# Loading an expert's up and gate matrices as single 4 MB transfers of 32 KB pieces

**Trace summary.** How to read it: one execution, slowest core, us unless ns; L and a number is a source line. 1 busy time by engine, 2 the same in 40 slices (tenths; PEclk the granted TensorE clock), 3 DMA queues, 4 the chain that set the end, 5 groups by cost and what they waited for, 6 DMA issues and landing times.

```text
span 1257.0 us, 17754 instructions
## 1 busy us (share of the span) xinstructions
PE 1155.7 (92%) x7400; PEld 566.7 (45%) x7400; DVE 330.3 (26%) x559; ACT 234.4 (19%) x381; POOL 116.3 (9%) x56
## 2 busy tenths in 40 slices
PE   4899999975999999999999999999999999999995
PEld 4889989974333333333333333333333333333332
DVE  3766865644111111111111111111111111111112
ACT  4565455323000100110010001010100100010001
POOL 3343443522000000000000000000000000000000
PEclk9999999995899999999999999999999999999998
DMA  7355446594699999999999999999999999999991
GB/s 251 103 165 167 134 135 198 168 386 204 275 426 428 429 427 427 430 427 428 429 427 429 429 428 429 429 428 429 428 428 429 427 429 430 428 428 428 428 429 57
DMA packets 69035, 447.42 MB, mean 356 GB/s; under 512 B 4193, under 2 KB 43445, under 8 KB 44437
## 3 DMA queue, kind: packets, MB, share of 16 engines
q1 hardware_dynamic: 67840, 444.87, 85.6%
q10 hardware_dynamic: 1173, 2.23, 0.5%
HBM read 446.04 MB, written 1.05 MB: 356 GB/s over the span
## 4 chain that ended last, share of the span: by engine, by line
issue 76%; PE 18%; DVE 3%; ACT 1%; DMA 1%; POOL 0%; DVEq 0%; ACTq 0%; POOLq 0%; SPq 0%
PE psum L374 13%; PE psum L386 2%; DVE work L796 1%; DMA ring<-in_w_in 1%; PE psum L479 1%; PE psum L421 1%; PE psum L418 0%; POOL h2b L1115 0%; ACT wH L638 0%; DVE normed L939 0%; PE psum L395 0%; DVE ph L802 0%; PE psum L433 0%; PE psum L446 0%; DVE work L801 0%
## 5 line engine op out<-in xcount | busy, mean ns | idle before, releaser
L516 PE MATMUL psum<-ring,work 128*64 128x512 f32 x3072 | 687.6, 597 | 40.8 <-DMA ring<-in_w_gate 25.6
L516 PEld LDWEIGHTS psum<-ring,work 128*64 128x64 f32 x3072 | 209.8, 137 | 495.6 <-issue 408.5
L996 DVE TENSOR_SCALAR work<-psum 128x512 f32<-128x512 f32 x32 | 22.1, 691 | 462.7 <-PE psum L516 462.7
L374 PE MATMUL psum<-hL,wH 128*128 128x256 f32 x400 | 116.3, 291 | 8.7 <-DVE hL L830 5.1
L755 ACT ACTIVATE work<-work 128x512 f32<-128x512 f32 x32 | 20.2, 630 | 550.3 <-DVE work L998 550.3
L374 PE MATMUL psum<-hH,wH 128*128 128x256 f32 x400 | 113.7, 284 | 0.0
L374 PE MATMUL psum<-hH,wL 128*128 128x256 f32 x400 | 113.7, 284 | 0.0
L1091 POOL TENSOR_TENSOR wL<-ring,wH 128x1024 fp32r<-128x1024 f32 x38 | 97.0, 2557 | 137.2 <-ACT wH L638 137.2
L998 DVE TENSOR_SCALAR work<-psum 128x512 f32<-128x512 f32 x32 | 22.1, 691 | 265.4 <-PE psum L516 265.4
L1081 POOL TENSOR_TENSOR small<-small,cst 128x2 f32<-128x2 f32 x3 | 2.1, 694 | 964.6 <-DVE small L789 964.6
L638 ACT CAST wH<-ring 128x1024 fp32r<-128x1024 f32 x76 | 76.8, 1048 | 49.1 <-PE psum L374 35.7
(11 more groups left out here) (161 smaller groups left out, 810.2 us busy)
## 6 DMA issues: line engine op xcount, KB each, us to landing
ring<-in_w_up SPq DMA_DIRECT2D x64, 2048.0 KB, 32.4
ring<-in_w_gate SPq DMA_DIRECT2D x64, 2048.0 KB, 34.3
ring<-in_w_down SPq DMA_DIRECT2D x64, 2048.0 KB, 35.6
ring<-in_w_in SPq DMA_DIRECT2D x26, 1024.0 KB, 5.0
ring<-in_w_conv_o SPq DMA_DIRECT2D x4, 1024.0 KB, 5.0
ring<-in_w_attn_o SPq DMA_DIRECT2D x4, 1024.0 KB, 5.7
ring<-in_w_out SPq DMA_DIRECT2D x4, 1024.0 KB, 5.1
xres<-in_x SPq DMA_DIRECT2D x1, 1024.0 KB, 7.3
```

The source lines that it names most:

```text
L374: mm = pe.matmul(bank(b, m * T, T), w[:, par, m, k, :], x[:, k, :], start=(k == 0 and x is low), stop=(k == KB - 1 and w is wL))
L516: mm = pe.matmul(psum[64 * h:64 * h + 64, b, :], src[:, k, :], w[:, k2, h * 512:(h + 1) * 512], start=(bias is None and k == 0), stop=(k = ...
L996: v.tensor_scalar(uc, psum[:, 4, :], LIMIT, -LIMIT, ALU.min, ALU.max)
```

**Old kernel.**

- median of 3 runs: 1262.36 us (1259.81 to 1262.89)
- the profiled execution: 1258.83 us, span 1257.0 us
- PE busy: 1155.7 us (92%), 7400 matmuls
- DVE, ACT, POOL busy: 26%, 19%, 9%
- DMA queue of SP: 67,840 packets, 444.87 MB, 85.6% of 16 engines' span
- matmuls with expert weights (L516): 687.6 us busy in 3072 instructions

**Task.**

```python
def expert_block(args):
    xblk, e = args
    g = xblk @ w_gate[e] + b_gate[e]
    u = xblk @ w_up[e] + b_up[e]
    g = jnp.minimum(g, SWIGLU_LIMIT)
    u = jnp.clip(u, -SWIGLU_LIMIT, SWIGLU_LIMIT)
    a = g * jax.nn.sigmoid(SWIGLU_ALPHA * g) * (u + 1.0)
    return a @ w_down[e] + b_down[e]
```

**Patch.** w_up and w_gate of an expert are each moved by one transfer of 4 MB into two neighbouring slots. A partition's part is one run of 32 KB, where two transfers moved 16 KB each. w_down stays at two transfers of 2 MB. To make the two slots of every pair neighbours in rising order, `PHYS` swaps the slots of halves 4 and 5. SP waits for both slots of a pair ahead of the one transfer: the loop over `h` calls `wait` twice, and `wait` leaves out the earlier count, which the later one contains. PE waits once for a whole w_up or w_gate, ahead of its first matmul, and still for each half of w_down. `uses` gives the semaphore value to wait for: the slots of odd halves are now counted up only by w_down, once in four experts.

```diff
-PHYS = [2, 3, 4, 5, 1, 0, 6, 7]
+PHYS = [2, 3, 4, 5, 0, 1, 6, 7]
...
-        experts = [A[n].rearrange("l e (p h r) n -> (l e) p h r n", p=P, r=RUN) for n in ("w_up", "w_gate")]
+        experts = [A[n].rearrange("l e (p r) n -> (l e) p r n", p=P) for n in ("w_up", "w_gate")]
...
             def load_expert(e, c, wait):
-                for r in range(EP):
+                for m in range(2):
+                    pair = [phys((c * EP + m * RUNS + h) % RING) for h in range(RUNS)]
+                    for h in range(RUNS):
+                        wait(m * RUNS + h, pair[h])
+                    src = experts[m][bass.ds(e, 1), :, :, :]
+                    sp.dma_start(ring[:, pair[0]:pair[-1] + 1, :].rearrange("p s n -> p (s n)"),
+                                 src.rearrange("a p r n -> p (a r n)")).then_inc(slot_full[pair[0]], 16)
+                for h in range(RUNS):
+                    r = 2 * RUNS + h
                     s = phys((c * EP + r) % RING)
                     wait(r, s)
-                    src = experts[r // RUNS][bass.ds(e, 1), :, r % RUNS, :, :]
+                    src = experts[2][bass.ds(e, 1), :, h, :, :]
                     sp.dma_start(ring[:, s, :], src.rearrange("a p r n -> p (a r n)")).then_inc(slot_full[s], 16)
...
                         if not (first and p < RING):
-                            sp.wait_ge(weights_used, it * (UNROLL * EP) + (p + 1 - RING))
+                            if r not in (0, RUNS):
+                                sp.wait_ge(weights_used, it * (UNROLL * EP) + (p + 1 - RING))
...
                     s = phys((c * EP + r) % RING)
-                    pe.wait_ge(slot_full[s], uses(c * EP + r))
+                    if r in (0, RUNS) or r >= 2 * RUNS:
+                        pe.wait_ge(slot_full[s], uses(c * EP + r))
...
                 def uses(p):
+                    if p % 2:
+                        return it * 16 + 16
                     return it * (16 * UNROLL * EP // RING) + 16 * (p // RING + 1)
```

More of the change, by code:

```diff
@@ L598, in uses @@
                     def uses(p):
-                        return j * 16 + 16 * (NE * EP // RING + 1)
+                        return j * 16 + 16 * ((NE // UNROLL if p % 2 else NE * EP // RING) + 1)
                     gather(j + (NE + 1))
```

**Predicted.** PE bounds early, the DMA once the ring's reserve is gone, near 705 us before the change. Terms +3.43 + 0.1 - 4.5 + 3.44 = +2.5 us on the median 1262.36 give 1264.9 us; range 1260.5 to 1269.5.

**Outcome.** Run time stayed within half a per cent, up by 0.21%.

The changed kernel takes 1264.89 us (median of 19 runs, 1261.07 to 1266.13), the kernel before 1261.53 us in the same runs. The ratio is 1.0021 with a 95% interval of 1.0013 to 1.0028, so +2.7 us: slower by a hair, within 0.3%. The means lie 2.7 us apart and the medians 3.4, because the executions of each kernel form two groups some 3 us apart (before, 8 near 1259.5 and 11 near 1262.5; after, 7 near 1261.7 and 12 near 1265.2) and a median moves with the mix. The forecast was +2.5 us and 1264.9.

A forecast was written before the change was run, and what follows sets the result against it.

The forecast's parts named there:

- Which resource bounds, and when: Expert loop: PE bounds early, the DMA late; in the changed kernel PE waits on w_gate from near 640 us.
- Restart, +3.4: First load into freed slots must wait for both, with the queue empty: 327.21 us instead of 323.78, +3.43 us.
- The second gap, +0.1: Load of w_up of expert 2 waits for both down slots of expert 0; queue runs dry slightly longer, +0.1 us.
- The bytes, -4.5: Restart to last w_gate landing: 61 matrices, each 9 packets fewer an engine at 8.2 ns, save 4.5 us.
- Case A: Rival: larger pieces save nothing, the rest stays; +7.0 us, 1269.4 us; chance 0.18.
- Cases B and C: Rivals: B, queue runs dry at paired releases, 1267.4 us, chance 0.10; C, 4 MB loads stream faster, 1256.2 us, 0.07.
- The tail, +3.4: After the last w_gate landing all 32 matmuls follow, not 16: +3.44 us; in steady turns the later finish costs nothing.
- PE's waits: Steady experts: PE waits for w_gate once, about 1.5 us, where it waited 1.48 us in two parts.
- Costed at nothing: Swapped w_down slots of expert 0: first half issued at 271.1 us instead of 258.49, covered by queued work; no cost.

The follow-up runs named there:

- the kernel with one split load: Changed kernel with only w_gate of expert 1 loaded as two halves again; ratio to the kernel before 1.0018.
- the two experiments: Changed kernel with 4 MB loads into slots that don't touch, 1.0057; kernel before with w_up and w_gate in 4 KB pieces, 1.0212; both ratios to the kernel before.
- the kernel with slots apart: Changed kernel with the slots of each pair not adjacent, so 32 KB lands as two 16 KB pieces; ratio to the kernel before 1.0057.
- the tail experiment: Changed kernel with only w_gate of the last expert loaded as two halves, a wait for each; ratio to the kernel before 1.0012.
- the bias experiment: Changed kernel with each 4 KB bias row written as 16 separate pieces of 256 bytes over 16 DMA engines; ratio to the kernel before 1.0049.

**Why the prediction was right.**

**Which resource bounds, and when:** right. PE runs unbroken at first, and the first wait on w_gate (0.40 us) comes at 635.03; near 640 was forecast.

**Restart, +3.4:** measured +3.49, and shown by taking it away (-3.3 us). **The second gap, +0.1:** too small to be read by itself; but the queue's margin of some 0.2 us at expert 2 is shown by the kernel with one split load, where the whole 3.4 us come back there.

**The bytes, -4.5:** measured -4.36 together with the gap. The chosen 8.2 ns a packet lay between bounds of 4.5 and 12. The change itself gives (4.36 + 0.1) / 549 = 8.1 ns, the two experiments 9.8 and 9.3. The three come together at 9.1, 9.8 and 9.3 ns if only the 61 x 8 pieces are counted and not the 61 completions; and the kernel with slots apart, which has the fewer completions alone, gained nothing by them (903.02 against 902.60 us). So the term was made of a ninth packet that shows no saving and a price somewhat too low, which cancel, and the agreement to 0.1 us is partly luck. Case A, no saving, is ruled out: the same transfers with 16 KB pieces are 4.8 us slower. That speaks against taking the Trainium skill's rule of 128 partitions and 1 MiB a transfer (DMA: Bandwidth & Descriptors, section Rules for kernel authors) as the end of what can be gained: with both met, the step from 16 to 32 KB a piece still gave 0.5% of the transfer time. Cases B and C did not occur: a dry queue would show as in the kernel with one split load, with windows of 5 us at 329 and 249 GB/s, and from 350 to 1220 us the changed kernel has none below 387 (share 0.90, at 745 us, with 429 and 462 in the two behind it), while the period of 29.53 us is the one forecast.

**The tail, +3.4:** measured +3.43. Its size was right. Its description was incomplete: the prediction said that the later finish of a steady turn costs nothing. It does cost nothing there, but it is carried over from expert to expert, so that at the end one late w_gate can't be mended by itself. Only the failed expectation of the tail experiment brought this out.

**PE's waits:** forecast as about 1.5 us once an expert. They are 1.60 to 1.63 us in two of three experts and nearly nothing in the third, because the clock falls in between and PE is later by 1.4 to 1.7 us. PE made that up before the next w_gate landed, so it cost nothing here; in the bias experiment the clock fell in the last block, and there it cost 1.7 us. PE's room is 29.5 against 27.8 us an expert; by an estimate from these numbers, a kernel with less room would have paid for it each time. That the waits and the fallen clock go together is what the rows show; that joining two short waits into one causes it was not tested apart, and six of the thirteen such waits passed without it.

**Costed at nothing:** the first-turn loads of w_down went out at 271.55 us, where 271.1 was forecast, and by 300 us the queue was empty as before (2 GB/s). Where the prediction speaks of 1.7 us "a turn", it means an expert, not the four experts of a turn of the loop.

**The time:** +2.7 us by the ratio, +2.56 by the three terms, +2.5 forecast. That the median of the changed kernel is the forecast 1264.9 is luck: it was reckoned from 1262.36 us, and the kernel before then came out at 1261.53.

**What to carry to other kernels.**

Where a ring of buffers is bound by transfers, a coarser transfer costs one release interval at the place where the queue starts again and up to one block of compute behind the last landing; weigh both against the packets saved, here 9 ns each an engine. Use coarse transfers in the steady part and fine ones at the two ends, and expect fine ones for the last load alone to give back only a part, here 0.5 to 1.6 of 3.4 us; whether fine ones over several of the last experts give back the rest was not tried. And count packets in the profile before reading an experiment on piece size: adjacent pieces were joined in all three edits here that made them.

**What was not expected of the hardware.**

PE's granted clock fell to 1.2 GHz behind seven of thirteen single waits of 1.6 us in an otherwise full PE, and made a block of 7.09 us last 8.5 to 8.8 us. No such fall shows where the wait was split into 0.24 and 1.24 us.

Spreading a 4 KB row over all 16 DMA engines as pieces of 256 bytes was dearer than leaving it on one, by 3.4 us over 30 experts.
